# The end of the work area moved by 20 words, and with it the base of the FFNs' token blocks

## The edit

One constant grows by 20 words. What follows from it: M_PARTS goes from 20332 to 20352, M_F from 20336 to 20352, M_STAGED from 52076 to 52096, and all that is placed from the end of the area moves by 20 words. M_RING, M_X, M_H and the other fixed words stay.

```diff
 M_Y2 = M_HID
 M_W2 = M_Y2 + KT * T
-M_END = 53100
+M_END = 53120
 M_ROOTS = 46720
 M_V = 46720
```

## What the kernel has to compute

```python
def _swiglu(h, w_gate, w_up, w_down):
    return (jax.nn.silu(h @ w_gate) * (h @ w_up)) @ w_down

# end of the first block
x_new = x_new + g2 * _swiglu(_modulate(x_new, norm_ffn_w[layer], sh2, sc2),
                             w_ffn_gate[layer], w_ffn_up[layer], w_ffn_down[layer])
# end of the second block
h = rms_norm(x) * (1 + sc2) + sh2
x = x + g2 * ((jax.nn.silu(h @ ffn_w_gate[l]) * (h @ ffn_w_up[l])) @ ffn_w_down[l])
```

## The kernel as it stood

| | before |
|---|---|
| time, median of 3 | 3682.88 us |
| the profiled execution's own time | 3701.95 us |
| its span | 3700.1 us |
| mean granted TensorE clock | 0.931 of full |
| TensorE matmul busy | 3355.5 us (91%), 15144 matmuls |
| TensorE weight load busy | 2487.0 us (67%) |
| VectorE busy | 1773.1 us (48%) |
| ScalarE busy | 1215.6 us (33%) |
| GpSimd busy | 602.1 us (16%) |

### One profiled run, no edit

The page is one execution under the profiler, slowest core; times in us unless marked ns, Lnnn a source line. Parts: engine busy times, 40 slices in busy tenths (PEclk is TensorE's granted clock), DMA queues, the critical chain, the costliest instruction groups (busy, mean ns, idle before and its releaser), DMA issues. The chain is left out here.

```text
span 3700.1 us, 38241 instructions
## 1 busy us (share of the span) xinstructions
PE 3355.5 (91%) x15144; PEld 2487.0 (67%) x15144; DVE 1773.1 (48%) x2730; ACT 1215.6 (33%) x1851; POOL 602.1 (16%) x588
## 2 busy tenths in 40 slices
PE   7999998897999979999998988988787979999997
PEld 4476544444787768887776776665465858888786
DVE  5547445446233464343764644354755464333344
ACT  2326522222322343332223332442211353333232
POOL 3100000000100054443000010010000044544000
PEclk7999997995999989999999999998898979999998
DMA  5430000000433122222963123233323122222543
GB/s 218 166 125 12 10 34 12 23 1 18 149 102 118 58 86 83 80 86 88 364 256 122 43 78 83 78 114 114 97 88 141 35 100 85 78 83 77 192 149 114
DMA packets 107547, 366.17 MB, mean 99 GB/s; under 512 B 13896, under 2 KB 33352, under 8 KB 89065
## 3 DMA queue, kind: packets, MB, share of 16 engines
q1 hardware_dynamic: 71480, 244.24, 18.7%
q0 software_dynamic: 19232, 111.05, 7.8%
q10 hardware_dynamic: 16656, 8.42, 1.3%
HBM read 300.63 MB, written 63.05 MB: 98 GB/s over the span
## 5 line engine op out<-in xcount | busy, mean ns | idle before, releaser
L2426 PE MATMUL banks<-hidden_high,down_high 128*128 128x512 f32 x704 | 278.0, 395 | 24.0 <-DVE hidden_low L2479 17.9
L2109 POOL TENSOR_TENSOR quad_raw<-quad_raw 128x512 f32<-128x512 f32 x176 | 257.2, 1462 | 241.5 <-DMA quad_raw<-in_w_gu 234.6
L2428 PE MATMUL banks<-hidden_high,down_low 128*128 128x512 f32 x704 | 276.6, 393 | 0.0
L2427 PE MATMUL banks<-hidden_low,down_high 128*128 128x512 f32 x704 | 276.3, 393 | 0.0
L2182 PE MATMUL banks<-block_t_high,quad_low 128*128 128x512 f32 x672 | 266.2, 396 | 0.0
L1584 PE MATMUL banks<-work,weight_ring 128*128 128x512 f32 (+1 forms) x640 | 265.4, 576 | 0.5 <-ACTq L4145 0.5
L1584 PEld LDWEIGHTS banks<-work,weight_ring 128*128 128x128 f32 x640 | 126.8, 201 | 130.3 <-issue 125.0
L2271 ACT ACTIVATE quad_partial<-banks 128x512 f32<-128x512 f32 x176 | 105.0, 598 | 290.9 <-PE banks L2182 279.1
L2182 PE MATMUL banks<-block_b_high,quad_low 128*128 128x512 f32 x504 | 199.5, 396 | 0.0
L2477 DVE TENSOR_TENSOR down_low<-down_raw,down_high 128x2048 fp32r<-128x2048 f32 x44 | 100.8, 2290 | 205.5 <-ACT down_high L2445 205.5
L2181 PE MATMUL banks<-block_t_low,quad_high_b 128*128 128x512 f32 x504 | 198.5, 394 | 0.0
(11 more groups left out here) (587 smaller groups left out, 7424.5 us busy)
## 6 DMA issues: line engine op xcount, KB each, us to landing
down_raw<-in_w_down SPq DMA_DIRECT2D x44, 1024.0 KB, 4.9
quad_raw<-in_w_gu SPq DMA_DIRECT2D x44, 768.0 KB, 4.3
condition_space<-in_mod_w POOLq DMA_DIRECT2D x24, 1024.0 KB, 7.9
ffn_hidden<-quad_gated SPq DMA_DIRECT2D x88, 256.0 KB, 2.0
hidden_raw<-ffn_hidden SPq DMA_DIRECT2D x44, 512.0 KB, 5.9
weight_ring<-in_w_merge SPq DMA_DIRECT2D x24, 512.0 KB, 3.7
weight_ring<-in_dft SPq DMA_DIRECT2D x12, 1024.0 KB, 5.2
quad_raw<-in_w_gu SPq DMA_DIRECT2D x44, 256.0 KB, 3.0
```

The source lines that it names most:

```text
L2109: e.tensor_tensor(self.weight(n, out), self.weight(n, a), self.weight(n, b), op).then_inc(self.sums.sem, 1)
L2426: e.matmul(bank, wh[:, k, m], hh[:, k], start=(p == 0 and k == 0), stop=False)
L2427: e.matmul(bank, wh[:, k, m], hl[:, k], start=False, stop=False)
L2428: mm = e.matmul(bank, wl[:, k, m], hh[:, k], start=False, stop=(p == NP - 1 and k == 1))
```

## Forecast, written ahead of the run

TensorE was taken to bound the kernel where the change acts, the FFNs' gate-and-up matmuls. Odd steps losing 0.56 us and even ones 0.45, eleven each in two FFNs, gave 22 us: 3683 - 22 = 3661 us, 8 in 10 between 3653 and 3675.

## Measured

Change in run time: -0.43%.

| | before | after |
|---|---|---|
| time, median of 12 | 3694.28 us (3679.22 to 3704.18) | 3676.28 us (3669.63 to 3687.29) |
| the profiled execution's own time | 3701.95 us | 3680.06 us |
| its span | 3700.1 us | 3678.1 us |
| mean granted TensorE clock | 0.931 | 0.932 |
| TensorE matmul busy | 3355.5 us | 3325.8 us |

The time is 0.9957 of before, with an interval of 0.994 to 0.9974; this ratio is 16 us less, with 10 to 22 us in the interval. The two medians are 18 us apart. Nine more runs of before have moved its median by 11 us from the three shown at first. The spans of the two profiled executions, at nearly the same granted clock, are 22.0 us apart.

The account below looks back on a forecast made before the run.

Parts of the forecast that it names:

- The sum of the prediction: Gate-and-up parts of both FFNs: eleven odd and eleven even steps in each lose 22 us together.
- an odd step: Gate-and-up step with weights at 0 and tokens at 48: predicted to lose 28 x 0.020 = 0.56 us.
- an even one: Gate-and-up step whose high weights share the tokens' 48, low ones not: predicted to lose 12 x 0.020 + 16 x 0.013 = 0.45 us.
- rule of some 7 ns for each matmul whose operands differ: FFN matmuls whose stationary and moving addresses differ modulo 64 words seem to pay some 7 ns each; none after the change.
- the output projections and down parts keep their length: Outside gate-and-up: operands there agree before and after, so no change in length was claimed.
- the lower chance: Whole kernel: 0.28 for a time within 0.5% of before, against 0.68 for faster by over 0.5%.
- The rival: Gate-and-up loop itself costs the 0.020 us a group; time stays 3683 us or a few above; 0.28 within 0.5%, 0.04 slower.

## Review

### Why the mechanism held and the forecast of the time did not

**The cause.** The main cause of the gain is that after the change the stationary and the moving operand of each FFN matmul (weights and tokens) begin at the same word modulo 64, counted in 4-byte words of a partition. Before, the gate-and-up weights lay at 0 and the token blocks at 48. A group of three matmuls took 0.700 us (0.693 where the high weights shared the 48), and a step of 28 groups 19.60 or 19.49 us. After, every step takes 19.04 us, 0.680 a group. From the first weight load to the end, the two gate-and-up parts became 10.86 and 11.61 us shorter in the traces, 22.5 us where the spans differ by 22.0; the steps behind the first alone gave 10.69 us in each FFN, 21.4 in all.

**It is the difference of the two places, not the multiple of 64.** The words are counted from the start of the kernel's own area, so only differences between two places are known in any case. With the token blocks left at 48 and all gate-and-up weights moved to 48 as well, a step took 19.04 us and the kernel 0.9932 of before [0.9916, 0.9949]. With the tokens at 0 and the weights at 48, steps took 19.60 us in one FFN and 19.23 in the other. With the tokens at 0 and the weights 8, 16 or 32 words above, they took 19.59, 19.59 and 19.53 us, by 64 words 19.05. Putting the weights and hidden tokens of the down projection 48 words apart raised its steps from 10.88 to 11.20 us and left those of the untouched area at 10.92.

**The sum of the prediction** was 0.56 us for an odd step, 0.45 for an even one, and 22 us in all. The trace gives 0.56 (19.60 to 19.04), 0.45 (19.49 to 19.04), and 21.4 us for the 42 steps behind the first of each FFN, where the sum has 21.3. Its rule of some 7 ns for each matmul whose operands differ does not fit its own even steps, though: where only the low weights lay apart, one matmul in three, a group still took 13 ns more. The sum used the measured groups and so did not suffer. It also said that the output projections and down parts keep their length. The stretch of the output projection that was compared did (5.44 us for eight groups). In the down part it was off by a little: steps on area 0 fell from 10.92 to 10.88 us. With the tokens and all gate-and-up weights at 48, and so area 0 at another place modulo 64 than the other two areas, they stayed at 10.92. The likely reason is the joint, where one area's tokens stream while the next area's weights load; that is read from this pattern, not tried by itself.

**Where the forecast failed.** The prediction took 3683 us, the median of three runs, as the base, subtracted 22 and gave 3661 us with a range of 3653 to 3675. The time came at 3676.28, just above the range, and the gain at 0.43%, within the 0.5% to which it had given the lower chance. The failed step is "That leaves 3683 - 22 = 3661 us": its base. Over 12 runs the kernel before takes 3694.28 us, and 3692.52 and 3692.12 in 17 and 15 more. From 3694 the same 22 us lead to 3672. Of the 15 us by which the forecast was too low, 11 are the base; the other 4 are the gain, 18 us between the medians where it had 22. The profile had a warning: its own execution took 3701.95 us, 19 us above the median of three. Two stretches show where executions differ. The time up to the first FFN's first weight load was 1240.99 to 1251.74 us over the eight traces, and the wait in the middle of the first down projection 13.2 to 20.2 us over all eight. These ranges, 11 and 7 us, are half and a third of the effect.

**What of the remaining difference.** The timed gain is 16 us with 10 to 22 in its interval, so 22 us lies at its edge. The kernel with tokens and gate-and-up weights at 48, whose steps are equally fast, gained 25 us by its ratio, with 19 to 31, and 22 us by the medians. Together they agree with 22. Whether the mean gain is a few us less could not be settled. One way in which it could be was seen: with the weights 48 words above the tokens, a mismatch cost 0.56 us a step in one stretch and 0.19 us in another of the same execution. But modulo 64 the weights of the kernel before lie 16 words above the tokens, and at that distance only the full price was seen: in its two traces (four FFNs), in both FFNs of the kernel with weights at 16, and in the down steps that were put apart (11.20 us in all four).

**The rival** of the prediction was that the longer groups belong to this loop, and that where one tile lies makes even and odd steps differ. Two kernels put it aside: with tokens and gate-and-up weights at 48 the loop loses its surcharge though the tokens stay in place, and the down projection gains one when only its addresses are changed.

The Trainium skill, "SBUF — State Buffer", section "Who interferes with whom", says that TensorE has two read ports, one for the moving operand and one for the weight load, that are independent, and that TensorE never waits on anyone. Here the matmul's pitch depends on where its own two operands lie to each other (226.7 ns against up to 233.3), so the measurement differs from "independent" in this point. That the two reads get in each other's way is the likely reading; no run shows the reads themselves.

### What to carry to other kernels

In a loop that TensorE bounds, look at the pitch of its matmuls in every stage: where the same shape takes 0.680 us a group in one stage and 0.700 in another, compare the first words of the stationary and the moving tile modulo 64. Placing both at a multiple of 64 words (256 bytes) of the layout is the simple way, but giving both the same offset does as much, and moving one alone may do nothing. An effect of half a per cent has to be forecast from a base of more than three runs, or given as a ratio.

### What the runs showed that was not expected

- The surcharge has more than one value. With the same code and addresses, tokens at 0 and weights at 48, a step took 19.60 us in the first FFN and 19.23 in the second, and in the kernel that also had its down projection edited 19.23 in both. Per matmul (84 a step) that is 233.3 and 228.9 ns against 226.7. Within a stretch it stays the same from step to step. What sets it is open; the address alone does not. The lower value was seen in three of these four stretches and at no other distance.
- A distance of 8 words cost as much as 16 (19.59 us a step), 32 hardly less (19.53), 64 nothing (19.05). Below 64 words the price does not grow with the distance.
- In even steps of the kernel before, 12 groups with only the low weights elsewhere (at 0, the rest at 48) took 8.32 us, 0.693 a group, two thirds of the full surcharge (0.700) although one of three matmuls has operands apart.
